# Trainium2, eight cores: a gated two-branch decoder layer, with the Ln of the denominators issued later, queries kept in zero-padded tiles of 128 rows, and the stores of branch results issued from Pool's queue

## The chip, the cores and the metric

One Trainium2 chip, all 8 cores, one program on every core (each core has its own data, no core waits for another). The metric is the device time of the slowest core in microseconds, the median of the runs shown. The profile is one further execution, read on its slowest core, core 3.

## What is computed

```python
h = rms_norm(x, norm_gain)
parts = split(h @ w_in)             # 66 column chunks of 128: q/k/v of 3 dilated groups, q/k/v of B, z_a, z_b, g_a, g_b
# mixer A: 8 heads of 64, three groups (window, dilation) = (128, 1), (512, 4), (2048, 16);
#          query t reads t - j * dilation, j = 0..128; ALiBi; q and k normalised per head;
#          the three groups are joined with weights proportional to their denominators
# mixer B: band of 128, 8 query heads, 2 kv heads, and a learned sink added to every denominator
a = o_a * silu(z_a);  b = o_b * silu(z_b)
mixed = sigmoid(g_a) * (a @ w_branch_a) + sigmoid(g_b) * (b @ w_branch_b)
y = x + mixed @ w_out
```

The prompt is 4 x 8192 tokens of 1024 features; each core takes half a sequence, 4096 tokens, and a halo of 2048 tokens before it. Besides it each core serves 16 of the 128 decode samples, and copies their key/value caches, shifted by one row, to the outputs. The last keys and values of the prompt are outputs too.

## The kernel before

**Tiling.** All tokens are handled in windows (`gw`) of 512 columns, 8 on a core, in two super-blocks `s` of 2048. Activations lie transposed, features on partitions. A projection is eight accumulated matmuls of 128 rows, 128 weight columns and 512 token columns (L1141), or for values 4 x 8 matmuls of 128 columns (L1138). A chunk of 128 outputs holds two heads of 64: head 0 in partitions 0 to 63 (`H0`), head 1 in 64 to 127 (`H1`).

**Stages.** The head and the halo (to about 268 us), mixer A (four chunks `c` of two heads, two super-blocks each), mixer B (eight windows, four chunks each), and the final stage (gates, merge, output projection and the decode samples' attention).

**One norm unit** (q or k). PE projects into one of three PSUM banks; ACT squares it (L1357, `sq`); PE sums over each head with a block matrix (L1152); ACT takes Ln and Exp(-0.5 x) (L1385, L1389, `nl`); DVE multiplies bank, gain and `nl` (L1535), writing bf16, and by that frees the bank. For a dilated query DVE writes to `sq`, and POOL copies from there into residue order (L1792), one instruction of 128 rows, into `q3T` or into one of six tiles `QR`. A plain query goes straight to `QR`.

**One attention tile** is 512 score columns of one head. PE makes the scores (L1179): the band form has three matmuls of 128, 256 and 128 columns, the dilated form four of 128. Key and query are both sliced to the 64 partitions of the head. ACT takes Exp (L1404), DVE multiplies with the mask (L1575), PE multiplies the values (L1199, "pv"), whose 128 output rows are the head's 64 result rows and its denominator repeated in the other 64. There are 512 tiles: 256 of each form; 128 of them (all band) are B's. A pv follows its score three tiles later (`LAG`). Scores, norm sums and transposes share three PSUM banks; the pv sums have one bank for each head (`UA`, `UB`).

**Finish.** For A, DVE adds the sum of the third group to the pv bank (L1582, `TT`); at the second head ACT takes Ln of the two denominators out of `TT`, two instructions of 64 rows (L1416, L1417), and this stands in ACT's queue right behind the step `fin`. For B, DVE copies the 64 result rows of the bank (L1588), and ACT takes Ln of the 64 denominator rows straight from PSUM with the sink as bias (L1429), for each head; the next pv into that bank waits for both. Then, as a step `finx`, ACT takes Exp(-x) (L1421), POOL multiplies with silu(z) (L1799) and with `TT` (A: L1805 and L1808, 64 rows each; B: L1810, 128 rows) into one of three tiles `AS`, and SP stores that to `scr_ab` (L1902) after waiting for POOL.

**Order.** `make_order` writes one list of steps which every engine's program walks through, taking its own part. Attention tiles are strewn between projections at a rate. `spread` moves ACT's second and third instructions of a unit (`rsq`, `silu2`, `silu3`, `finx`) behind other ACT steps: one queue `due`, one entry let go after each ACT step, and all of them before the sixth matmul of a unit and before most other steps:

```python
if (what == "mm" and n == 5) or (what == "post" and u.kind not in ("norm", "silu")) or what in ("kout", "piece", "send"):
    while due:
        advance()
```

**Queues.** SP issues the loads of `xT`, halo keys and values, x, and the stores of outputs and of `scr_ab`. ACT issues the bulk copies of the caches. POOL issues weights, halo stores, the cache rows of the decode part, and y. All run in the order of the list. `Region("ra")` of 32 KB a partition holds `xTh` in the halo stage, then `O3`, `q3T`, `QR`, `SZ`, `AS`, and later `WOUT` and `CT`.

## Time and profile before

| | us |
|---|---|
| median of 3 runs | 2263.51 |
| lowest, highest | 2255.23, 2271.31 |
| the profiled execution, its own time | 2244.81 |
| span of its slowest core (3) | 2243.2 |
| spans of the eight cores | 2224.5 to 2243.2 |
| mean granted clock of the cores | 0.923 to 0.928 |

The span runs from the first to the last instruction of a core. On core 3, PE is busy 1866.2 us (83% of the span), DVE 1232.4, ACT 1187.6, POOL 432.6. The granted clock is told as a part of 2.4 GHz; it has two levels in the records, 1 and 0.5. The busy time of PE is modelled for its ends, so the distance between starts is the better measure of what a matmul takes. PEld is the load of weights, which runs beside PE.

### The profile page before, as it was taken

How to read it: one execution, taken by the hardware profiler on the slowest of the kernel's cores; microseconds unless marked ns; L12 is line 12 of the kernel's file. 1: busy time of each engine (PE TensorE's matmuls, PEld its weight loads, DVE VectorE, ACT ScalarE, POOL GpSimd, SP SyncE). 2: the span in 40 equal slices, each digit the busy share in tenths (PEclk: the TensorE clock that was granted, in tenths of full speed). 3: DMA queues.
4: the chain of work that ended last, by engine and by line, in shares of the span. 5: the costliest groups of instructions: out<-in, count | busy, mean ns of one | idle time of the engine just before them, and what ended most of it. 6: DMA issues, size and time to landing. Idle time of an engine off the chain costs nothing.

```text
span 2243.2 us, 44235 instructions; the slowest of 8 cores (2224.5 to 2243.2 us)
## 1 busy us (share of the span) xinstructions
PE 1866.2 (83%) x14352; PEld 1059.9 (47%) x14352; DVE 1232.4 (55%) x1948; ACT 1187.6 (53%) x2190; POOL 432.6 (19%) x513
## 2 busy tenths in 40 slices
PE   3677676888899968988869898884887899999996
PEld 1454453554555536555445554442443445444443
DVE  3544355545455534555525556673774677667763
ACT  3544365667476745767637685785887111111110
POOL 1132102113112221121311212331223011111111
PEclk8798887999899988999979998897998999999998
DMA  7597766789857895659866688797455577666765
GB/s 177 146 219 202 143 160 136 150 171 184 183 163 154 177 200 140 172 144 207 160 151 172 167 173 188 155 167 161 141 169 135 162 212 226 203 211 200 198 181 150
DMA packets 133134, 387.66 MB, mean 173 GB/s; under 512 B 15392, under 2 KB 87600, under 8 KB 128656
## 3 DMA queue, kind: packets, MB, share of 16 engines
q10 hardware_dynamic: 5680, 178.06, 32.8%
q1 hardware_dynamic: 97024, 119.95, 19.8%
q0 software_dynamic: 30208, 86.82, 17.7%
q8 instruction: 124, 2.03, 0.4%
q14 instruction: 98, 0.80, 0.2%
HBM read 360.08 MB, written 230.06 MB: 263 GB/s over the span
## 4 chain that ended last, share of the span: by engine, by line
PE 60%; ACT 11%; issue 9%; DVE 8%; DMA 8%; ACTq 1%; another core or an unknown queue 1%; POOL 0%; DVEq 0%; SPq 0%; POOLq 0%
PE ps L1141 19%; PE ps L1252 9%; PE ps L1138 8%; PE ps L1199 6%; PE ps L1179 5%; PE ps L1271 5%; PE ps L1284 4%; PE ps L1152 2%; DMA rw<-win 2%; DMA sa<-ra 2%; ACT nl L1385 2%; DVE pt L1575 2%; DMA xT<-scr_x 2%; ACT expt L1404 2%; ACT sq L1357 1%
## 5 line engine op out<-in xcount | busy, mean ns | idle before, releaser
L1141 PE MATMUL ps<-xT,rw 128*128 128x512 bf16 x2368 | 629.3, 401 | 52.5 <-DMA xT<-scr_x 34.4
L1575 DVE TENSOR_TENSOR pt<-expt,mask 128x512 bf16<-128x512 f32 x512 | 379.1, 756 | 228.8 <-ACT expt L1404 207.7
L1141 PEld LDWEIGHTS ps<-xT,rw 128*128 128x128 bf16 x2368 | 235.7, 104 | 291.4 <-issue 100.0
L1404 ACT ACTIVATE expt<-ps 128x512 f32<-128x512 f32 x512 | 298.8, 602 | 94.2 <-PE ps L1179 87.0
L1357 ACT ACTIVATE sq<-ps 128x512 bf16<-128x512 f32 x257 | 151.4, 589 | 222.1 <-PE ps L1141 221.2
L1385 ACT ACTIVATE nl<-ps,epsS 128x512 f32<-128x512 f32 x257 | 175.8, 684 | 150.0 <-PE ps L1152 143.0
L1138 PE MATMUL ps<-rw,xT 128*128 128x128 bf16 x3328 | 224.0, 226 | 12.4 <-issue 11.0
L1138 PEld LDWEIGHTS ps<-rw,xT 128*128 128x128 bf16 x3328 | 212.7, 121 | 20.7 <-issue 14.5
L1199 PE MATMUL ps<-pt,rd 128*128 128x128 bf16 (+1 forms) x1280 | 186.7, 277 | 12.4 <-DVE pt L1575 6.5
L1792 POOL COPY ra<-sq 128x512 bf16<-128x512 bf16 x64 | 67.1, 1048 | 650.2 <-DVE sq L1535 575.7
L1179 PE MATMUL ps<-ra,rd 64*128 64x128 bf16 (+1 forms) x1280 | 157.1, 237 | 38.5 <-DVE ra L1614 25.8
L1152 PE MATMUL ps<-sq,bonesB 128*128 128x512 bf16 x257 | 99.0, 385 | 101.4 <-ACT sq L1357 98.2
L1389 ACT ACTIVATE nl<-nl 128x512 f32<-128x512 f32 x257 | 161.5, 628 | 7.7 <-ACT nl L1385 0.8
L1799 POOL TENSOR_TENSOR ld<-ld,ra 128x512 f32<-128x512 f32 x64 | 76.0, 1187 | 458.0 <-ACT ld L1421 429.0
L1252 PE MATMUL ps<-xT,rc 128*128 128x512 bf16 x640 | 151.8, 384 | 10.0 <-DVE ra L1566 5.5
L1476 ACT ACTIVATE rw<-rw 128x8 f32<-128x8 f32 x64 | 13.3, 208 | 261.1 <-DVE rw L1676 261.1
L1179 PEld LDWEIGHTS ps<-ra,rd 64*128 64x128 bf16 x1280 | 77.2, 104 | 150.6 <-issue 138.1
L1199 PEld LDWEIGHTS ps<-pt,rd 128*128 128x128 bf16 x1280 | 101.0, 109 | 71.5 <-issue 56.2
L1271 PE MATMUL ps<-rw,rb 128*128 128x512 bf16 x512 | 122.6, 383 | 6.0 <-DVE rd L1636 6.0
L1284 PE MATMUL ps<-ra,rd 128*128 128x512 bf16 x512 | 121.4, 382 | 4.5 <-DVE ld L1641 3.8
L1535 DVE SCALAR_TENSOR_TENSOR rd<-ps,qkgS,nl 128x512 bf16<-128x512 f32 (+2 forms) x90 | 65.1, 723 | 97.1 <-ACT nl L1389 96.2
L1535 DVE SCALAR_TENSOR_TENSOR sq<-ps,qkgS,nl 128x512 bf16<-128x512 f32 x64 | 48.1, 751 | 121.9 <-ACT nl L1389 121.8
(172 smaller groups left out, 2500.2 us busy)
## 6 DMA issues: line engine op xcount, KB each, us to landing
xT<-scr_x SPq DMA_DIRECT2D x40, 1024.0 KB, 10.5
sa<-ca ACTq DMA_DIRECT2D x32, 1020.0 KB, 8.9
ra<-ca POOLq DMA_DIRECT2D x48, 512.0 KB, 6.4
rw<-win POOLq DMA_DIRECT2D x72, 256.0 KB, 13.9
rb<-x SPq DMA_DIRECT2D x32, 512.0 KB, 6.1
rb<-xh SPq DMA_DIRECT2D x16, 512.0 KB, 7.5
scr_x<-xT POOLq DMA_DIRECT2D x8, 1024.0 KB, 9.3
scr_ab<-ra SPq DMA_DIRECT2D x64, 128.0 KB, 5.3
```

Of the source, the lines that this page charges most:

```text
L1138: ins = pe.matmul(bank[:, 128 * i:128 * i + 128], lhsT=x_of(u)[:, k, off:off + step * 127 + 1:step], rhs=wt[:, k, :], start=(k == 0), stop ...
L1141: ins = pe.matmul(bank[:, 0:u.ncols], lhsT=wt[:, n, :], rhs=rhs, start=(n == 0), stop=(n == 7))
L1179: ins = pe.matmul(PS[3 + u.st][:, c0:c0 + w], lhsT=kap[rows, :], rhs=qap[rows, :], start=True, stop=True)
L1199: ins = pe.matmul(o(ub), lhsT=vap[:, 0:128] if u.h == 0 else vap[:, 64:192], rhs=PT[u.t % 4][:, c0:c0 + w], start=u.first and i == 0, stop ...
L1252: ins = pe.matmul(PS[u.bank][:, :], lhsT=WG[u.j][:, n, :], rhs=xT[:, n, 512 * u.w:512 * u.w + 512], start=(n == 0), stop=(n == 7))
L1271: ins = pe.matmul(PS[4 + half][:, :], lhsT=(WPA, WPB)[half][:, k, 128 * u.j:128 * u.j + 128], rhs=AB[u.gw % 2][:, 4 * half + k, :], start= ...
L1284: ins = pe.matmul(PS[UA if u.half == 0 else UB][:, :], lhsT=MIX[u.gw % 2][:, n, 128 * u.b:128 * u.b + 128], rhs=WOUT[:, n, 512 * u.half:51 ...
L1357: act.activation(out=SQ[u.si][:, 0:u.ncols], in_=PS[u.bank][:, 0:u.ncols], func=AF.Square).then_inc(s_sq, 1)
L1385: act.activation(out=nl[:, 0:u.ncols], in_=PS[3 + u.st][:, 0:u.ncols], func=AF.Ln, bias=epsS[:, 0:1], scale=1.0).then_inc(s_ln, 1)
L1389: act.activation(out=nl[:, 0:u.ncols], in_=nl[:, 0:u.ncols], func=AF.Exp, scale=-0.5).then_inc(s_rn, 1)
L1404: act.activation(out=EXPT[u.t % 3][:, :], in_=PS[3 + u.st][:, :], func=AF.Exp, scale=0.125).then_inc(s_exp, 1)
L1575: dve.tensor_tensor(out=PT[u.t % 4][:, :].rearrange("p (a c) -> p a c", c=256), in0=EXPT[u.t % 3][:, :].rearrange("p (a c) -> p a c", c=25 ...
```

## The change

- Query tiles get two planes of 128 rows. Plane `h` holds the rows of head `h` and zeros in the other 64, which are written once (`s_qzero`). A score matmul takes all 128 partitions of the key tile and of plane `h`; the zeros take out the other head. (B's key tiles already hold their kv head in both halves.)
- So DVE writes a plain query by two instructions of 64 rows, and POOL copies a dilated one by two of 64 rows, the second after the first is done.
- The Ln of the denominators becomes a step `finl`, let go after three further ACT steps and no longer driven out by the flushes in `spread`; `finx` follows it. B works like A: DVE copies all 128 rows of the bank to `TT`, ACT takes Ln from there by two instructions of 64 rows, POOL multiplies by two of 64 rows.
- The store to `scr_ab` is issued by POOL, behind its own multiplication.
- `Region("ra")` grows to 42 KB; three small buffers of B's last keys and values move into `CT[1]`, with waits added.

```diff
-    q3T = RA.carve([128, SBT], BF16)
-    QR = RA.many(6, [128, 512], BF16)
+    q3T = RA.carve([128, 2, SBT], BF16)
+    QRA = RA.carve([128, 12, 512], BF16)
+    QR = [QRA[:, 2 * i:2 * i + 2, :] for i in range(6)]
...
+    BKF, BKO, BVO = CT[1][:, 0:512], CT[1][:, 512:640], CT[1][:, 640:768]
...
-                uq1 = norm_unit((k, CH_Q(1, c)), xfill[w], "x", 0, [(ALL, QR[q1])], q_tile=qr_tile[q1])
+                uq1 = norm_unit((k, CH_Q(1, c)), xfill[w], "x", 0, [(H0, QR[q1][H0, 0, :]), (H1, QR[q1][H1, 1, :])], q_tile=qr_tile[q1])
...
         for step in steps:
             what, u, n = step
-            if (what == "mm" and n == 5) or (what == "post" and u.kind not in ("norm", "silu")) or what in ("kout", "piece", "send"):
+            if what in ("piece", "send") or (what == "post" and u.kind in ("fload", "abl", "sstart", "merge")):
                 while due:
-                    advance()
+                    advance(0)
+            elif (what == "mm" and n == 5) or (what == "post" and u.kind not in ("norm", "silu")) or what == "kout":
+                while any(d[0] not in ("finl", "finx") for d in due):
+                    advance(next(i for i, d in enumerate(due) if d[0] not in ("finl", "finx")))
+            fins = [d[1] for d in due if d[0] in ("finl", "finx")]
+            must = u.sz_fin if what == "post" and u.kind == "silu" else fins[0] if what == "fin" and len(fins) > 1 else None
+            while any(d[1] is must for d in due):
+                advance(next(i for i, d in enumerate(due) if d[1] is must))
...
             elif what == "fin" and u.kind in ("A", "B") and u.h == 1:
-                due.append(("finx", u))
+                due.append(["finl", u, 3])
...
                 psum_free(q, u.st_old)
-                rows = H0 if u.h == 0 else H1
+                q.wait_ge(s_qzero, 4)
                 for ks, kap, qap, c0, w in u.s:
-                    ins = pe.matmul(PS[3 + u.st][:, c0:c0 + w], lhsT=kap[rows, :], rhs=qap[rows, :], start=True, stop=True)
+                    ins = pe.matmul(PS[3 + u.st][:, c0:c0 + w], lhsT=kap, rhs=qap, start=True, stop=True)
...
                         q.wait_ge(s_tta, old.q + 1)
-                        if old.kind == "B":
-                            q.wait_ge(s_ldl, old.ln + 1)
...
+                if u is first_q:
+                    q.wait_ge(s_proj, last_halo + 1)
+                    for i, R in ((0, H1), (1, H0)):
+                        dve.memset(q3T[R, i, :], 0.0).then_inc(s_qzero, 1)
+                        dve.memset(QRA[R, i:12:2, :], 0.0).then_inc(s_qzero, 1)
...
-                dve.tensor_copy(out=TT[u.ti][R, :], in_=PS[ub][R, :]).then_inc(s_tta, 1)
+                dve.tensor_copy(out=TT[u.ti][:, :], in_=PS[UA if u.h == 0 else UB][:, :]).then_inc(s_tta, 1)
...
-                    pool.tensor_copy(out=u.qdst, in_=SQ[u.si][:, :].rearrange("p (i r) -> p r i", r=u.step)).then_inc(s_qre, 1)
+                    qsrc = SQ[u.si][:, :].rearrange("p (i r) -> p r i", r=u.step)
+                    pool.tensor_copy(out=u.qdst[H0, 0], in_=qsrc[H0]).then_inc(s_qr0, 1)
+                    q.wait_ge(s_qr0, u.r + 1)
+                    pool.tensor_copy(out=u.qdst[H1, 1], in_=qsrc[H1]).then_inc(s_qre, 1)
...
                 prev = (s_asm, u.f + 1)
+                q.wait_ge(*prev)
+                pool.dma_start(out=scr_ab[u.gw, :, (0 if u.kind == "A" else 4) + u.c, :], in_=a[:, :]).then_inc(d_as[u.ai], 16)
...
-            elif what == "fin" and u.kind in ("A", "B") and u.h == 1:
-                q.wait_ge(s_asm, u.f + 1)
-                sp.dma_start(out=scr_ab[u.gw, :, (0 if u.kind == "A" else 4) + u.c, :], in_=AS[u.ai][:, :]).then_inc(d_as[u.ai], 16)
```

## Rows read from the trace of the kernel before

**Rows 1.** Windows: us; PE, PEld, DVE, ACT, POOL busy (instructions); clock; DMA; GB/s

```profile
268.00:1405.00 1137.00, 965.87 (x8140) 594.09 (x8140) 583.39 (x854) 730.74 (x1304) 219.54 (x213) 0.92 0.73 167
1405.00:1730.00 325.00, 247.71 (x1672) 120.92 (x1673) 203.54 (x341) 253.78 (x443) 92.73 (x86) 0.90 0.67 157
1730.00:2243.00 513.00, 483.64 (x3005) 232.34 (x3003) 335.12 (x603) 84.07 (x192) 71.55 (x131) 0.98 0.65 193
...
1560.00:1700.00 140.00, 117.93 (x812) 58.21 (x810) 98.32 (x159) 121.42 (x215) 40.73 (x32) 0.99 0.52 155
```

**Rows 2.** Chain of waits by line, mixer A (268 to 1405), then B

```profile
by line: PE ps L1141 27.9%; PE ps L1138 12.4%; PE ps L1199 10.0%; PE ps L1179 9.2%; issue 9.1%; DMA xT<-scr_x 3.3%; PE ps L1152 3.2%; another core or an unknown queue 2.7%; ACT nl L1385 2.3%; DVE pt L1575 2.1%; ACT ld L1417 1.6%; ACT nl L13
...
by line: PE ps L1141 17.3%; issue 13.7%; DMA sa<-ra 13.1%; ACT expt L1404 6.8%; PE ps L1199 6.0%; PE ps L1179 5.7%; DVE pt L1575 4.1%; ACT sq L1357 3.2%; ACT ld L1429 3.0%; ACT nl L1375 2.4%; DVE rd L1535 2.3%; ACT nl L1385 2.3%; PE ps L115
```

**Rows 3.** Who waited for whom, A's stretch, then B's; total, times, longest us

```profile
PE ps L1152 <- ACT sq L1357: 57.3, 29, 5.5
PE ps L1141 <- DMA xT<-scr_x: 34.4, 3, 17.5
...
ACT ld L1416 <- DVE tt L1582: 58.0, 32, 3.7
...
PE ps L1179 <- DVE ra L1614: 25.8, 2, 25.5
```

**Rows 4.** Timeline of PE in B (start us, us, what, count)

```profile
1599.64 0.38 PE L1141 MATMUL ps<-xT,rw 128*128 128x512 bf16 x1
...
1599.95 0.39 PE L1179 MATMUL ps<-ra,rd 64*128 64x128 bf16 x3
...
1600.27 0.39 PE L1199 MATMUL ps<-pt,rd 128*128 128x256 bf16 x3
...
1600.60 0.39 PE L1179 MATMUL ps<-ra,rd 64*128 64x128 bf16 x3
...
1600.92 0.39 PE L1199 MATMUL ps<-pt,rd 128*128 128x256 bf16 x3
...
1601.15 1.50 PE L1138 MATMUL ps<-rw,xT 128*128 128x128 bf16 x24
```

**Rows 5.** Timeline of PE in A

```profile
809.02 0.38 PE L1152 MATMUL ps<-sq,bonesB 128*128 128x512 bf16 x1
...
809.24 0.59 PE L1141 MATMUL ps<-xT,rw 128*128 128x512 bf16 x2
...
809.76 0.41 PE L1179 MATMUL ps<-ra,rd 64*128 64x128 bf16 x4
...
810.11 0.40 PE L1199 MATMUL ps<-pt,rd 128*128 128x256 bf16 x3
```

**Rows 6.** Groups by form: busy us, mean ns of one, idle before

```profile
L1179 PE MATMUL ps<-ra,rd 64*128 64x128 bf16 x1024 | 156.9, 226 | 38.5 <-DVE ra L1614 25.8 <-ACT expt L1404 10.1 <-ACT rb L1399 1.5
L1179 PE MATMUL ps<-ra,rd 64*128 64x256 bf16 x256 | 72.0, 281 | 0.0
L1792 POOL COPY ra<-sq 128x512 bf16<-128x512 bf16 x64 | 67.1, 1048 | 650.2 <-DVE sq L1535 575.7 <-PE ps L1141 72.9 <-POOL ra L1808 0.6
L1179 PE MATMUL ps<-ra,rc 64*128 64x128 bf16 x512 | 58.8, 237 | 2.5 <-issue 2.4
L1284 PEld LDWEIGHTS ps<-ra,rd 128*128 128x128 bf16 x512 | 49.3, 98 | 62.1 <-issue 7.6
L1808 POOL TENSOR_TENSOR ra<-tt,ld 64x512 bf16<-64x512 f32 x32 | 47.5, 1483 | 4.6
L1810 POOL TENSOR_TENSOR ra<-tt,ld 128x512 bf16<-128x512 f32 x32 | 41.6, 1300 | 9.1 <-POOL ld L1799 9.1
L1832 POOL DMA_DIRECT2D y<-ld x32 | 17.4, 544 | 209.3 <-DVE ld L1641 209.3
L1535 DVE SCALAR_TENSOR_TENSOR rd<-ps,qkgS,nl 64x512 bf16<-64x512 f32 x16 | 12.0, 750 | 8.4 <-ACT nl L1389 8.2
L1540 DVE COPY rd<-rd 64x512 bf16<-64x512 bf16 x8 | 2.4, 304 | 0.8
```

More of the change, by code:

```diff
@@ L758, in build_program @@
                 kv = c // 2
-                band_tiles(after, c, h, ks[kv], vs[kv], kps[kv], vps[kv], [uq], QR[qi], True, fins[h])
+                band_tiles(after, c, h, ks[kv], vs[kv], kps[kv], vps[kv], [uq], QR[qi][:, h, :], True, fins[h])
             qr_tile[qi] = fins[1].t_last = len(A) - 1
@@ L921, in has_act, with advance @@
             return u.kind in ("norm", "silu") or (u.kind == "v" and u.vout is not None)
-        return what in ("score", "kout") or (what == "fin" and (u.kind != "A" or u.h == 1))
+        return what in ("score", "kout") or (what == "fin" and u.kind == "ev3")
     def spread(steps):
         out, due = [], []
-        def advance():
-            what, u = due.pop(0)
+        after = {"silu2": "silu3", "finl": "finx"}
+        def advance(i):
+            what, u, k = due.pop(i)
             out.append((what, u, 0))
-            if what == "silu2":
-                due.append(("silu3", u))
+            if what in after:
+                due.append([after[what], u, 1])
@@ new lines, in spread @@
+            fins = [d[1] for d in due if d[0] in ("finl", "finx")]
+            must = u.sz_fin if what == "post" and u.kind == "silu" else fins[0] if what == "fin" and len(fins) > 1 else None
+            while any(d[1] is must for d in due):
+                advance(next(i for i, d in enumerate(due) if d[1] is must))
+            out.append(step)
+            if has_act(what, u):
+                for d in due:
+                    d[2] -= 1
+                ready = [i for i, d in enumerate(due) if d[2] <= 0]
+                if ready:
+                    advance(ready[0])
@@ L1082, in build_program @@
     NX = count["xld"]
+    first_q = next(u for u in M if u.kind == "norm" and u.step)
+    last_halo = max(u.p for u in M[:n_halo] if u.kind in ("norm", "v"))
     last_sproj = max(u.p for u in M if u.kind == "sproj")
```

87 lines of the change are left out of this document (34 added, 53 removed).

## The prediction, made before the changed kernel was run

> **What bounds the kernel now.** I read the windows by stage first [rows 1], then the chain of waits of A and of B [rows 2], who waited for whom [rows 3], and last the timeline of PE, start by start [rows 4, 5].
>
> The windows say that PE is the fullest engine nearly everywhere: 966 of 1137 us in A and 484 of 513 in the final stage. In A, ACT follows with 731 us (64%) and DVE with 583. B is another case: in its undisturbed part, 1560 to 1700, ACT is busy 121 of 140 us (87%), and PE 118 (84%) [rows 1]. So in A time taken from PE is time taken from the kernel, as long as no second limit comes up. In B it is so only until ACT is full.
>
> The chain agrees. In A it runs through PE's matmuls (28 + 12 + 10 + 9 + 3%), and 9.1% of it is "issue": PE waited for nothing that the profile shows. That is 0.091 x 1137 = 103 us. In B "issue" is 13.7%, 44 us [rows 2].
>
> The timeline shows what that is. A matmul of 512 columns is followed after 0.22 us by the next one (809.02 to 809.24) [rows 5], but by a score only after 0.31 (1599.64 to 1599.95) [rows 4]. A pv tile, 512 columns in all, hands over to a projection after 0.23 us (1600.92 to 1601.15), but to a score after 0.33 (1600.27 to 1600.60). A score tile, also 512 columns, hands over to pv after 0.32 to 0.33 us [rows 4], and in the dilated form after 0.35 (809.76 to 810.11) [rows 5]. Three changes of instruction group cost nothing, and both edges of a score tile cost 0.09 to 0.10 us each. What sets the score apart is that it alone uses 64 of the 128 rows. I take it that passing between 64-row and 128-row matmuls costs about 0.10 us each time, and 0.19 to 0.20 us a tile.
>
> **The change part by part.**
>
> *Scores of 128 rows.* 1024 + 512 matmuls of 128 columns and 256 of 256 [rows 6]: the band form has two and one in a tile, the dilated form four of 128, so there are 256 + (1536 - 512)/4 = 512 tiles, 384 in A, 128 in B. The number and columns of the matmuls stay. Both edges of each tile go: 384 x 0.195 = 75 us in A, 128 x 0.195 = 25 us in B. In A the chain's "issue" (103 us) is large enough to hold all 75, so these gaps do end last there. But what is now hidden under them comes up: PE waits for ACT's square 57 us already (29 times) [rows 3], and a shorter tile covers less of it. I count three quarters, 57 us; the ends are a third (25) and all (75). In B, ACT has 19 us of idle time in 140 [rows 1], so at most 13% can go before it is full, and it never gets quite full. I count 9 of the 25 us; ends 0 and 25. Sum 66; ends 25 and 100.
>
> *Ln later.* In A, ACT stands at L1416 for 58.0 us in 32 waits for DVE's sum [rows 3], with the next tile's Exp behind it; L1417 has 1.6% of A's chain, 18 us [rows 2]. Three ACT steps later the sum is long done. The work is the same, two instructions of 64 rows. In B the two Ln leave the way of the next pv into that bank (L1429 has 3.0% of B's chain, 10 us [rows 2]); what is late next there is ACT itself, which has as much to do as before. I count half of the 28 us, 14; ends 0 and 45.
>
> *Zeroing.* Four memsets of 64 rows, 2 x (2048 + 3072) columns, stand once in DVE's queue ahead of the first query of A, and the first score waits for them. The nearest row is the 64-row bf16 copy, 304 ns for 512 columns [rows 6]: 20 x 0.304 = 6 us. At the 750 ns of the 512 columns out of PSUM it would be 15. Part of it lies beside projections; I count 4; ends 0 and 15.
>
> *Queries written in halves.* 64 plain queries (32 in A, 32 in B) get a second DVE instruction of 750 ns [rows 6]: 24 us more in A, where DVE is busy 51%, and 24 in B, where it is busy 63% [rows 1]. It delays the release of a projection bank by 0.75 us, and the masks queued behind it. Three banks cover most. If it were bare it would be 48 us; I count 5.
>
> *POOL.* 64 copies of 1048 ns become two each of the same 512 columns, at most +67 us. B's 32 multiplications (1300 ns) become two of 64 rows at about 1300 and 1483, +48 us. 64 stores at some 544 ns, the price of a y store, +35 us [rows 6]. POOL's 312 us in A and B [rows 1] become some 460 of 1462, so it does not become the bound. Its delay counts: a copied query is ready 1.05 us later, or up to 1.05 + 0.55 + the second wait if a finish stands ahead of it. PE's waits in A name POOL not once, and q units are listed well ahead of their tiles. So I count 0; bare, it would be 64 x 1.05 = 67 us.
>
> *Stores off SP.* SP no longer stands behind POOL before it issues the next `xT` and halo loads. PE's stalls for `xT` (34.4 us, three times, longest 17.5 [rows 3]) come where a chunk's last outputs are stored and DMA is full, not from that wait. I expect them to stay, and the shorter stage to push the same bytes into less time (DMA share 0.73 [rows 1]): 5 us lost; ends 5 gained and 15 lost. The stall of 25.8 us in B on a row store [rows 3] stays too.
>
> *Final stage and halo.* Same work; 0.
>
> Sum: -57 - 9 - 14 + 4 + 5 + 0 + 5 = -66 us on the profiled execution's 2244.8, a factor of 0.9706. The median shown is 2263.5, 0.8% above the profiled execution; by the same factor it comes to 2197 us.
>
> **A rule that speaks against it.** In A's and B's score tiles the weights of each matmul are other than those of the one before; the starts still follow each other by the columns alone, as 0.33 us for 512 columns and one edge shows [rows 4]. The same holds where all 128 rows are used: three matmuls of pv with three value blocks take 0.23 us [rows 4]. The Trainium skill, TensorE: Matmul & The Clock Gate, section "Part 3: Packing small matmuls — row/col tiling", says that a load of weights runs beside matmuls in flight only when its row group is another one. By that rule the full-height score would lay its loads bare, as in the rival below; the trace's pv tiles speak against it, and the sum goes by them.
>
> **The rivals.**
>
> 1. *ACT takes over* (0.20). With PE's gaps gone PE waits for squares and Exps instead: of the 75 us in A only a third comes (25), in B nothing, the Ln gives 14, the costs stay: -25 - 14 + 14 = -25 us, 2238. For it: the 57.3 us of waits for ACT, and 87% in B. Against: ACT is at 64% in A.
>
> 2. *The gap doesn't come from the rows* (0.06). If it belongs to the change of bank or to a semaphore wait, it stays; then only Ln and the costs are left, -14 + 14 = 0, 2263. Against: the step from norm sum to projection changes bank and weights and costs nothing [rows 5].
>
> 3. *Slower: bare weight loads* (0.06). A 128-row load takes 98 ns [rows 6]. If it can't run beside a score matmul as it does beside the others, 1792 matmuls x 0.098 = 176 us come on against 100 that go, and ACT and the Ln do not matter then: +76 us plus the 14 of costs, less 14: 2244.8 + 76, by the same scaling 2340. It decides from 100/1792 = 56 ns bare per matmul. Against: pv, whose loads are of that size and shape, shows none.
>
> 4. *More than counted* (0.10). All 100 us of gaps, all of the Ln's chain share (28), costs 14, and with a denser PE less time at the lower clock: A's mean clock is 0.92, so 2 x 0.08 x 1137 = 182 us lie at 1.2 GHz, and a fifth less of it gives 18: -132, 2130.
>
> My forecast has 0.58. It and rival 4 are faster by over 1%, and most of rival 1 too (2238 is 1.1% less; I give it 0.15 of its 0.20). About 1% is what a measurement of this kernel can tell from no change. So faster 0.83, within 1% 0.11, slower 0.06. The likeliest case's own range is 2165 to 2230. The range of 8 in 10 takes in rival 1 and leaves out rival 4's far end: 2150 to 2248.
>
> **What would show it.** Right: in the changed timeline a score tile follows a 512-column matmul after 0.22 us and hands over after 0.22 to 0.25; PEld rows of scores show 128 rows at 98 ns; A shrinks from 1137 to about 1075 us and B from 325 to about 310; ACT's wait for L1582 is gone; PE's wait for squares grows from 57 us. ACT is busy over 87% in B. The final stage stays at 513. Wrong: edges of 0.31 still there (rival 2); starts of score matmuls 0.1 us or more apart (rival 3); PE waiting at scores for POOL's copies, or A unchanged with PE at under 80%.

## The result, and the profile of the changed kernel

| | before | after |
|---|---|---|
| median of the runs (15 each, same chip) | 2263.51 us | 2282.48 us |
| lowest | 2252.20 | 2273.45 |
| ratio, 95% interval | | 1.008 (1.0057 to 1.0102) |
| the profiled execution, span of its slowest core | 2243.2 (core 3) | 2276.7 (core 4) |

The change made the kernel 0.8% slower; 2197 was predicted, and the range ended at 2248. Some executions of every kernel are slower by some per cent, with a lower granted clock on the cores of one die or both; the medians count them, and the ratios leave them out. The profiled execution of before lies below all its 15 timed runs, so two traces set side by side overstate the loss (33 us of span against 19 of medians). The ratios carry the verdicts, and the traces show where the time is.

Windows by stage of the changed kernel: A from 20 us after the first score to the last sum, then B, then the rest (columns as in [rows 1]).

```profile
278.00:1382.00 1104.00, 871.62 (x8018) 609.89 (x8137) 613.65 (x888) 728.67 (x1303) 294.53 (x304) 0.92 0.79 172
1382.00:1742.00 360.00, 250.88 (x1643) 143.89 (x1667) 230.88 (x369) 247.54 (x438) 148.12 (x142) 0.84 0.63 144
1742.00:2276.00 534.00, 485.28 (x2956) 233.94 (x3011) 337.46 (x606) 87.84 (x198) 80.85 (x139) 0.96 0.65 184
```

A is 33 us shorter. PE's busy time in it is 94 us lower (some 13 of them, an estimate, only because 119 matmul records are missing: 8018 against 8137 loads), so PE's idle time there rose by about 50 to 60. B, for which 310 us had been expected, takes 360. The stage ahead of A grew by 10 us, the final stage by 21.

These lines set one slowest core against another, and core 3 of before was the longest of its eight in A. The medians of all eight cores of each trace are steadier. They are cut at the first score, A's last sum (the step `fin`) and the last score:

| us, median of eight cores | first score at | A | B | last score to end |
|---|---|---|---|---|
| before | 247 | 1137 | 325 | 525 |
| after | 258 | 1114 | 353 | 539 |

So the change took 23 us or more out of A (before's one profile is short there, as the timed runs say) and put 11 in front of it, 28 into B and 14 into the final stage.

Look at PE and the clock in B: PE is busy as long as before (251 against 248 us) although the padding takes some 20 us out of it; the clock fell from 0.90 to 0.84 [rows 1].

PE's timeline in B, to be laid beside [rows 4]:

```profile
1613.71 0.38 PE L1182 MATMUL ps<-ra,rd 128*128 128x128 bf16 x3
1613.93 0.38 PE L1200 MATMUL ps<-pt,rd 128*128 128x256 bf16 x3
1614.15 0.38 PE L1182 MATMUL ps<-ra,rd 128*128 128x128 bf16 x3
1614.37 0.38 PE L1200 MATMUL ps<-pt,rd 128*128 128x256 bf16 x3
...
1615.04 0.38 PE L1144 MATMUL ps<-xT,rw 128*128 128x512 bf16 x1
```

Every hand-over (from the start of one group of matmuls to the start of the next) is 0.22 us here; the 0.10 us at each edge of a score tile are gone, in both directions. These gaps belonged to the 64 rows, as the prediction took it (the expectations below call them drains). The loads and matmuls of the score line:

```profile
L1182 PEld LDWEIGHTS ps<-ra,rd x1280: 95/98/233, 323.1 to 1736.7; 128*128 128x128 bf16 x183
L1182 PE MATMUL ps<-ra,rd x1280: 216/219/421, 323.3 to 1736.8; 128*128 128x128 bf16 x165, 128*128 128x256 bf16 x18
L1182 PEld LDWEIGHTS ps<-ra,rc x512: 141/149/167, 259.7 to 1292.7; 128*128 128x128 bf16 x171
...
1614.10 0.21 PEld L1182 LDWEIGHTS ps<-ra,rd 128*128 128x128 bf16 x3
...
722.70 0.41 PE L1182 MATMUL ps<-ra,rc 128*128 128x128 bf16 x4
722.95 0.39 PE L1200 MATMUL ps<-pt,rc 128*128 128x128 bf16 x4
```

1280 loads take 98 ns each (median), as foreseen. The records of three of them span 0.21 us together, beside three matmuls that hand over after 0.22 us: no load is laid bare there. The other 512 loads, of keys that lie in `rc`, take 149 ns, and four of them leave a hand-over of 0.25 us (722.70 to 722.95), so some 0.03 us of such a tile stay.

Who waited for whom, first A, then B of the changed kernel, and last two lines of B of the kernel before:

```profile
PE ps L1144 <- DMA xT<-scr_x: 43.6, 3, 18.8
PE ps L1164 <- DVE rb L1539: 20.7, 17, 2.9
PE ps L1209 <- DVE rb L1498: 19.7, 4, 6.1
PE ps L1200 <- DVE pt L1579: 14.6, 11, 4.9
...
DVE ra L1539 <- ACT nl L1390: 75.5, 23, 5.0
...
PE ps L1200 <- DVE tt L1591: 47.6, 22, 9.8
...
ACT ld L1422 <- DVE tt L1591: 16.8, 7, 5.2
...
DVE ra L1535 <- ACT nl L1389: 35.6, 21, 2.8
...
PE ps L1199 <- DVE tt L1588: 4.5, 6, 1.0
```

In A, PE's waits for squares did not grow: they fell from 57.3 us to 17.1 (8.8 before norm sums, 8.3 before projections). In B two waits grew: PE stands 22 times at a pv for VectorE's copy of the bank (L1591), 47.6 us instead of 4.5, and VectorE stands at norms (L1539) for ScalarE's `nl`, 75.5 us instead of 35.6. That ScalarE's Ln waits for the copy is new, but small, 16.8 us in 7 waits. The timeline shows all three in one group of B:

```profile
1529.46 0.72 ACT L1422 ACTIVATE ld<-tt,skW 64x512 f32<-64x512 f32 x1 [2.57 <-DVE tt L1591]
...
1530.21 0.72 ACT L1423 ACTIVATE ld<-tt,skW 64x512 f32<-64x512 f32 x1
...
1531.02 0.63 ACT L1427 ACTIVATE ld<-ld 128x512 f32<-128x512 f32 x1
...
1531.56 0.67 ACT L1386 ACTIVATE nl<-ps,epsS 128x512 f32<-128x512 f32 x1
...
1533.40 1.52 DVE L1539 SCALAR_TENSOR_TENSOR ra<-ps,qkgS,nl 64x512 bf16<-64x512 f32 x2 [2.30 <-ACT nl L1390]
...
1536.54 0.69 DVE L1591 COPY tt<-ps 128x512 f32<-128x512 f32 x1
...
1537.52 0.51 PE L1200 MATMUL ps<-pt,rd 128*128 128x256 bf16 x3 [2.56 <-DVE tt L1591]
```

ScalarE waits 2.57 us for the copy, then does Ln, Ln, Exp of the finish in one block, and only then the norm's Ln. VectorE stands 2.30 us for that norm, the next bank's copy comes behind it in order, and PE waits 2.56 us for the copy. So each engine waits for one that waits for another.

### The profile page after: what moved, and what is told of

Read it like the earlier page. It is cut to its first block, busy times and chain, and to the rows that moved or that the text cites. A ratio compares the mean times of both kernels' runs of the same rounds, so it can differ in the third digit from the quotient of the medians.

```text
span 2276.7 us, 44124 instructions; the slowest of 8 cores (2233.0 to 2276.7 us)
## 1 busy us (share of the span) xinstructions
PE 1776.0 (78%) x14138; PEld 1100.5 (48%) x14352; DVE 1300.8 (57%) x2016; ACT 1182.5 (52%) x2188; POOL 576.9 (25%) x673
## 4 chain that ended last, share of the span: by engine, by line
PE 50%; ACT 12%; issue 12%; DMA 11%; DVE 9%; another core or an unknown queue 2%; SPq 2%; ACTq 1%; POOL 1%; DVEq 0%; POOLq 0%
PE ps L1144 16%; PE ps L1253 9%; PE ps L1141 7%; DMA rw<-win 5%; PE ps L1272 4%; PE ps L1284 3%; PE ps L1200 3%; PE ps L1182 3%; DMA scr_ab<-ra 2%; ACT expt L1405 2%; ACT nl L1386 2%; DVE pt L1579 2%; ACT nl L1390 2%; PE ps L1155 2%
## 5 line engine op out<-in xcount | busy, mean ns | idle before, releaser
L1144 PE MATMUL ps<-xT,rw 128*128 128x512 bf16 x2254 | 618.2, 407 | 93.7 <-DMA xT<-scr_x 43.6
L1579 DVE TENSOR_TENSOR pt<-expt,mask 128x512 bf16<-128x512 f32 x512 | 394.0, 785 | 225.1 <-ACT expt L1405 212.9
L1200 PE MATMUL ps<-pt,rd 128*128 128x128 bf16 (+1 forms) x1280 | 186.8, 277 | 62.8 <-DVE tt L1591 47.6
L1796 POOL COPY ra<-sq 64x512 bf16<-64x512 bf16 x64 | 66.2, 1034 | 591.4 <-DVE sq L1539 494.9
L1539 DVE SCALAR_TENSOR_TENSOR ra<-ps,qkgS,nl 64x512 bf16<-64x512 f32 (+1 forms) x129 | 96.7, 750 | 152.2 <-ACT nl L1390 140.5
L1182 PE MATMUL ps<-ra,rd 128*128 128x128 bf16 (+1 forms) x1280 | 159.1, 243 | 29.7 <-ACT expt L1405 16.4
L1805 POOL TENSOR_TENSOR ld<-ld,ra 128x512 f32<-128x512 f32 x64 | 74.5, 1164 | 335.1 <-ACT ld L1427 334.4
L1200 PEld LDWEIGHTS ps<-pt,rd 128*128 128x128 bf16 x1280 | 118.9, 112 | 77.9 <-issue 68.1
L1182 PEld LDWEIGHTS ps<-ra,rd 128*128 128x128 bf16 x1280 | 107.7, 111 | 87.7 <-issue 51.5
L1539 DVE SCALAR_TENSOR_TENSOR rd<-ps,qkgS,nl 128x512 bf16<-128x512 f32 (+2 forms) x90 | 64.9, 723 | 105.2 <-ACT nl L1390 104.5
L1155 PE MATMUL ps<-sq,bonesB 128*128 128x512 bf16 (+1 forms) x219 | 86.4, 394 | 45.1 <-ACT sq L1357 40.9
## 6 DMA issues: line engine op xcount, KB each, us to landing
xT<-scr_x SPq DMA_DIRECT2D x40, 1024.0 KB, 16.3
```

The source lines that it names most:

```text
L1144: ins = pe.matmul(bank[:, 0:u.ncols], lhsT=wt[:, n, :], rhs=rhs, start=(n == 0), stop=(n == 7))
L1182: ins = pe.matmul(PS[3 + u.st][:, c0:c0 + w], lhsT=kap, rhs=qap, start=True, stop=True)
L1200: ins = pe.matmul(o(ub), lhsT=vap[:, 0:128] if u.h == 0 else vap[:, 64:192], rhs=PT[u.t % 4][:, c0:c0 + w], start=u.first and i == 0, stop ...
L1539: ins = dve.scalar_tensor_tensor(out=dst, in0=bank[rows, 0:nc_], scalar=qkgS[rows, u.gcol:u.gcol + 1], in1=nl[rows, 0:nc_], op0=ALU.mult, ...
L1579: dve.tensor_tensor(out=PT[u.t % 4][:, :].rearrange("p (a c) -> p a c", c=256), in0=EXPT[u.t % 3][:, :].rearrange("p (a c) -> p a c", c=25 ...
```

## The experiments

All ratios are to the kernel before, run on the same chip in the same series, five rounds each, with a 95% interval. Stage times that are called medians are read on all eight cores, as in the table above. A's length differs by up to 27 us between single executions of kernels that time the same (before 1137, split_only 1150, store_only 1164), so only B, the stage ahead of A and the final stage are compared closely.

### One part at a time

**Padding alone** (the change's query tiles, score matmuls, memsets and Pool copies; Ln and stores as before).

```diff
+                        dve.memset(q3T[R, i, :], 0.0).then_inc(s_qzero, 1)
+                        dve.memset(QRA[R, i:12:2, :], 0.0).then_inc(s_qzero, 1)
...
+                    ins = pe.matmul(..., lhsT=kap, rhs=qap, start=True, stop=True)
```

> Padded queries alone (two planes, split copies, zeroing), finish and stores as before. Theory F (the loss sits in the new finish: Ln of both kinds handled alike, three ACT instructions in a block, one TT tile per head): this kernel has the gain without the loss, 30 to 60 us under before (ratio 0.973 to 0.987), B's stretch under 330 us. Theory P (padding itself gives nothing in the end, because the freed time becomes waits for ACT and more time at the lower clock): ratio 0.995 to 1.01. Theory S (the loss sits in POOL's queue with the stores): also under before, by 20 to 40 us.

Measured: 2244.63 us, 0.9917 (0.9885 to 0.995): 19 us faster, not 57 + 9, and between the ranges of theories F and P. The zeroing stands on the path to the first score, which starts at 257 us instead of 247 (medians). Its rows, and PE's wait for the query behind it (window 200 to 277 us):

```profile
L1530 DVE MEMSET ra<- 64x3072 bf16 x2 | 5.2, 2618 | 1.2 <-issue 0.6 <-ACT nl L1391 0.6
L1529 DVE MEMSET ra<- 64x2048 bf16 x2 | 3.5, 1765 | 2.1 <-ACT nl L1391 1.6 <-issue 0.5
```
```profile
PE ps L1142 <- DVE sq L1543: 10.5, 1, 10.5
```

B gained nothing (median 326 us against 325). PE's wait for VectorE's copy of the bank grew there:

```profile
PE ps L1200 <- DVE tt L1596: 25.1, 19, 1.6
```

It was 4.5 us before, and the 21 us more are as much as the busy time that the gaps took in B (full_rows, below). Both parts of the padding bring it: the queries in halves alone 15.3 us (split_only), the gaps taken out alone 12.3 (full_rows).

**Later Ln alone** (`spread`, the steps `finl` and `finx`, B's new finish; stores issued by SP at `finx`).

```diff
-                due.append(("finx", u))
+                due.append(["finl", u, 3])
...
-            elif what == "fin" and u.kind in ("A", "B") and u.h == 1:
+            elif what == "finx":
                 q.wait_ge(s_asm, u.f + 1)
                 sp.dma_start(out=scr_ab[...], in_=AS[u.ai][:, :])...
```

> The later Ln and the new finish of B alone; queries of 64 rows as before, stores still issued by SP, at the step of the multiplication. Theory F: slower than before by 20 to 50 us (ratio 1.01 to 1.022), nearly all of it in B, with PE waiting at pv for DVE's copy of the bank. Theories P and S: within 0.5% of before, or a little faster through A's missing wait for the sum (58 us of ACT's idle time).

Measured: 2316.17 us, 1.023 (1.0193 to 1.0268). The part costed at -14 us costs 52, a little more than theory F's 20 to 50. Stage B of its slowest core:

```profile
1407.00:1781.00 374.00, 272.40 (x1658) 130.86 (x1684) 222.90 (x341) 248.89 (x441) 134.26 (x114) 0.84 0.57 136
```

374 us against 325 [rows 1]. By the medians of eight cores B takes 364 us against 325, and the final stage 536 against 525: B has most of the loss, and the final stage some 11 us. In this B, PE waits 33.9 us in 19 times for VectorE's copy (4.5 in 6 before), VectorE 81.8 us for `nl` (35.6), and the Ln 18.2 us in 8 times for the copy:

```profile
PE ps L1199 <- DVE tt L1583: 33.9, 19, 3.2
...
DVE ra L1531 <- ACT nl L1388: 81.8, 22, 6.2
...
ACT ld L1420 <- DVE tt L1583: 18.2, 8, 4.3
```

**Stores alone**

```diff
-                sp.dma_start(out=scr_ab[...], in_=AS[u.ai][:, :]).then_inc(d_as[u.ai], 16)
+                pool.dma_start(out=scr_ab[...], in_=a[:, :]).then_inc(d_as[u.ai], 16)
```

> Only the 64 stores of branch results move from SP's queue to POOL's. Theory S: slower by 10 to 30 us, with weight loads landing later (19.5 us median in the changed kernel against 13.9). Theories F and P: ratio 0.995 to 1.005.

Measured: 2265.71 us, 1.0008 (0.9986 to 1.003): nothing.

**Padding and later Ln, stores on SP** (the change without its third part: the first two diffs together).

> The changed kernel with its stores back on SP, issued at the step of the multiplication. Theory S: 10 to 30 us faster than the changed kernel, so ratio 0.995 to 1.003 to before. Theories F and P: as the changed kernel, ratio 1.004 to 1.012.

Measured: 2301.11 us, 1.0177 (1.0143 to 1.0211), slower than any of the theories had it. The whole change is at 1.008, so with the later finish the stores on Pool are worth 1%, though alone they are worth nothing. SP's wait in this kernel (280 to 1740 us), and a wait of VectorE in B with PE's behind it:

```profile
SPq L43 <- POOL ra L1813: 620.1, 48, 45.8
...
DVE ra L1617 <- DMA sa<-ra: 29.1, 1, 29.1
...
PE ps L1182 <- DVE ra L1617: 28.7, 2, 28.1
```

In the changed kernel SP has no wait for Pool, and the other two waits are gone as well, but for 2 us, on all eight cores. `sa<-ra` is the store of a decode row, which SP issues; PE's stall on it is the one of 25.8 us in [rows 3]. B is 14 us shorter in the changed kernel (medians, 353 against 367), which is most of what the stores on Pool are worth there. The loads of `xT` do not land sooner (median 16.3 us against 16.1). With the stores alone on Pool the stall is gone too (1.3 us at PE are left), and yet the kernel gains nothing; why was not found.

**Queries in halves alone** (two VectorE instructions and two Pool copies for a query, 64-row scores).

```diff
-"x", 0, [(ALL, QR[q1])]
+"x", 0, [(H0, QR[q1][H0, :]), (H1, QR[q1][H1, :])]
...
+                    pool.tensor_copy(out=u.qdst[H0], in_=qsrc[H0]).then_inc(s_qr0, 1)
+                    q.wait_ge(s_qr0, u.r + 1)
+                    pool.tensor_copy(out=u.qdst[H1], in_=qsrc[H1]).then_inc(s_qre, 1)
```

> Scores of 64 rows as before; only the writing of queries is split, two DVE instructions for a plain one, two copies of 64 rows on POOL for a dilated one. Theory D (the second instructions of DVE and POOL eat what the gaps give back): slower by 15 to 40 us, ratio 1.007 to 1.018. Theory W (the freed time turns into waits whatever DVE does, because the same transfers and ACT set the pace): within 0.4%, 0.997 to 1.004.

Measured: 2254.14 us, 1.0003 (0.9976 to 1.0029). Costed at 5 with an end of 48; Pool's second copy at 0 with an end of 67. Together they are 0, as theory W said.

### Why the later Ln costs

**B's new finish in the old order of steps** (copies of 128 rows, a tile for each head, two multiplications, both Ln out of `TT` right behind the second head's `fin`, and no pv waits for a Ln; the lines below show the place of the Ln).

```diff
             out.append(step)
+            if what == "fin" and u.kind in ("A", "B") and u.h == 1:
+                out.append(("finl", u, 0))
```

> B's new finish alone, in the old order of steps: DVE copies all 128 rows, Ln of both heads out of SBUF at the second head's step, one TT tile for each head, two multiplications on POOL. Stores by SP as before. Theory F1 (what it does costs: tiles held twice as long, POOL's second multiplication, Ln waiting for DVE): slower by 20 to 45 us, ratio 1.009 to 1.02. Theory F2 (the new order of ACT's queue costs): within 0.4%.

Measured: 2333.43 us, 1.0325 (1.0262 to 1.0387), 73 us slower and worse than with the new order (1.023; B's median is 392 us against 364). B of its slowest core:

```profile
1393.00:1798.00 405.00, 284.54 (x1681) 133.54 (x1679) 210.44 (x343) 254.92 (x444) 130.05 (x114) 0.81 0.51 126
```

**The new order with B's old Ln** (`spread` as in the change, one clause kept, B's Ln at `fin` from PSUM).

```diff
-        return what in ("score", "kout") or (what == "fin" and u.kind == "ev3")
+        return what in ("score", "kout") or (what == "fin" and u.kind != "A")
```

> The new order of steps alone: A's Ln and everybody's Exp and multiplication are let go later and no longer driven out by the flushes; B's Ln still from PSUM at each head; stores by SP at the step of the multiplication. Theory F2: slower by 20 to 45 us, ratio 1.009 to 1.02. Theory F1: within 0.5%, or faster by up to 15 us through A.

Measured: 2268.8 us, 1.0077 (1.005 to 1.0105): the order alone costs 17 us, less than theory F2's 20 and more than theory F1's 0.5%. In B (1386 to 1726) PE's wait for VectorE's copy rises from 4.5 us, though here no Ln waits for it:

```profile
PE ps L1211 <- DVE tt L1600: 22.5, 16, 2.4
```

A's share of this order is a gain (a_late, below, 0.9967), so B's share costs more, about 25 us (1.0077 against 0.9967). The traces show 16 of them: B's median is 334 us against 325, the final stage's 532 against 525.

**Two tiles and two multiplications, Ln still from PSUM**

```diff
-                    if u.h == 0:
-                        u.ti, u.ti_old = rTT.take(u)
+                    u.ti, u.ti_old = rTT.take(u)
...
-                    pool.tensor_tensor(out=a[:, :], in0=TT[u.ti][:, :], in1=ld[:, :], op=ALU.mult).then_inc(s_asm, 1)
+                pool.tensor_tensor(out=a[H0, :], in0=TT[u.other.ti][H0, :], in1=ld[H0, :], ...)
+                pool.tensor_tensor(out=a[H1, :], in0=TT[u.ti][H1, :], in1=ld[H1, :], ...)
```

> The kernel before, with one thing of the new finish of B: each head of a group of B has a TT tile of its own and Pool multiplies in two halves, as A does; the Ln still reads PSUM. It is the control for ln_tt. Theory (the loss in B comes from Ln waiting for VectorE's copy): within 5 us of before. Rival (the ring of four TT tiles, of which a group now takes two, and Pool's second multiplication hold VectorE's copies): 20 to 70 us slower, all in B.

Measured: 2281.26 us, 1.0067 (1.0041 to 1.0094): 15 us slower. The theory said within 5, the rival 20 to 70; neither held. Two 64-row multiplications and two tiles a group have a price of their own, and the two were not parted. B is 8 us longer (medians, 333 against 325), the final stage 6.

**The same, and each Ln reads the copy, at its old place** (and the next pv no longer waits for the Ln)

```diff
-                dve.tensor_copy(out=TT[u.ti][R, :], in_=PS[ub][R, :]).then_inc(s_tta, 1)
+                dve.tensor_copy(out=TT[u.ti][:, :], in_=PS[ub][:, :]).then_inc(s_tta, 1)
-                q.wait_ge(s_pv, u.t + 1)
+                q.wait_ge(s_tta, u.q + 1)
-                act.activation(out=ld[R, :], in_=PS[ub][X, :], func=AF.Ln, ...)
+                act.activation(out=ld[R, :], in_=TT[u.ti][X, :], func=AF.Ln, ...)
```

> twotile, and VectorE copies the whole bank (128 rows at the same width) and each head's Ln reads that copy instead of PSUM, at its old place in ScalarE's order, so it waits for the copy where it waited for the pv matmuls. Theory: ScalarE, in order, stands at Ln until VectorE has come to the copy behind its masks and norms; the Exp of the next scores and the squares stand behind it; B loses 30 to 70 us (the finish of finb_only cost 71 in B). Rival: only the two Ln in one block at the second head cost, then this is within 10 us of twotile, or faster, since the bank is free before Ln.

Measured: 2361.13 us, 1.0444 (1.0408 to 1.0479): 85 us on top of its control, more than the 30 to 70 expected. B (1410 to 1843), the window and two waits:

```profile
1410.00:1843.00 433.00, 290.68 (x1673) 132.95 (x1674) 213.16 (x341) 253.66 (x443) 132.43 (x117) 0.79 0.47 118
```
```profile
ACT ld L1425 <- DVE tt L1584: 118.2, 62, 6.1
...
PE ps L1151 <- ACT sq L1353: 69.2, 21, 5.5
```

So a Ln that reads the copy costs 85 us by itself at its old place; B alone grows by 71 (medians, 404 against 333). ScalarE stands 118 us in 62 waits for a copy that VectorE makes in 0.68 us but only after its masks and norms; the squares stand behind those Ln in ScalarE's order, and PE stands 69 us for them. That a pv waits for the copy alone, as the change wanted, was worth less than the wait that it put in front of ScalarE, the engine that B had least room on (87% in [rows 1]).

In the change itself this wait is mostly avoided by the later place (16.8 us are left, 18.2 in late_only), and the later place has its own price. If the parts add, which no run shows, late_only's 52 us are 7 gained in A, about 25 for B's finish in the new order, 15 for two tiles and two multiplications, and about 19 for the Ln that reads the copy.

**A's Ln later alone** (B as before).

```diff
-                due.append(("finx", u))
+                due.append(["finl", u, 3] if u.kind == "A" else ["finx", u, 1])
```

> The kernel before, with A's finish alone later: the two Ln of a group of A three steps after the sum, then Exp, with the rule that the silu of the same buffer comes after it; B's steps and the order around them as before. Theory: the wait of the Ln for VectorE's sum (58 us in A) goes, and since what stands behind it on ScalarE is mostly ready by then, little of it comes back: 0 to 6 us faster. By the term of the prediction it would be 14 us faster. The step order that served A and B together cost 17 us with B's Ln untouched; if that was B's share (its stage grew by 11 us, A's shrank by 4), this run has no loss in B.

Measured: 2258.83 us, 0.9967 (0.9941 to 0.9992). The waits of the Ln for VectorE's sum (58.0 us in 32, [rows 3]) are gone, and about 7 of the 58 us come out (6 by the medians). PE's wait for squares in A fell with them, from 57.3 us to 13.7, and that too brought no more.

### Where the gaps' time went

**Five of the six query tiles zeroed at the kernel's start**

```diff
         dve.memset(onesB[:, :], 1.0).then_inc(s_mset, 1)
+        for i, R in ((0, H1), (1, H0)):
+            dve.memset(QRA[R, i + 2:12:2, :], 0.0).then_inc(s_qzero, 1)
```

> Padded queries alone, with five of the six query tiles laid behind the halo's x and zeroed at the kernel's start, so that some 4 us of memsets are left in front of the first query instead of 9. If those memsets stand bare before PE (10.45 us of wait in the kernel with padding alone), the first score comes 5 to 7 us earlier and the time is 4 to 7 us under that kernel's (ratio 0.987 to 0.991 to before). If they were covered, no difference (0.9917).

Measured: 2226.27 us against 2255.18, 0.9872 (0.9826 to 0.9918). PE's wait ahead of A falls from 10.5 us to 5.1, and the first score starts at 251 us instead of 257 (medians). The kernel gains 29 us where padding alone gained 19; the two intervals overlap, and the traces show 6 of the 10 us.

**The gaps taken out and nothing put in** (so that every score is the sum over both heads)

```diff
-                    ins = pe.matmul(..., lhsT=kap[rows, :], rhs=qap[rows, :], start=True, stop=True)
+                    ins = pe.matmul(..., lhsT=kap, rhs=qap, start=True, stop=True)
```

> The kernel before with one change: a score matmul uses all 128 rows of keys and queries, without any padding. Each score is then the sum over both heads (that part is computed otherwise). Nothing is zeroed, no query is written in halves, no second copy on Pool: only the passing between 64-row and 128-row matmuls goes. Theory A (the waits that take the drains' place are the norm's chain itself): 15 to 30 us faster than before, like the padding's 19 to 29. Theory B (the padding's gain is eaten by what the padding adds: queries in halves on VectorE, two Pool copies, zeroing, which cost nothing alone but do once PE has no slack): 50 to 75 us faster than before.

Measured: 2220.5 us against 2246.07, 0.988 (0.9846 to 0.9915): 27 us. This is the upper end of what any padding can give in this order of steps, and pad_early is at it. The windows of A and B, and PE's first wait in A:

```profile
267.00:1366.00 1099.00, 895.18 (x8126) 618.31 (x8123) 579.95 (x850) 723.96 (x1298) 219.27 (x212) 0.91 0.77 172
1366.00:1694.00 328.00, 226.32 (x1676) 131.65 (x1675) 205.22 (x341) 253.30 (x443) 92.95 (x86) 0.90 0.74 155
```
```profile
PE ps L1152 <- ACT sq L1356: 74.9, 39, 5.6
```

In A, PE's busy time falls by 71 us (966 to 895) and in B by 21 (248 to 226): the count of the gaps, 75 and 25, was nearly right. A's window is 38 us shorter on the slowest core and 27 by the medians (1110 against 1137), B's not at all (324 against 325). On the slowest core A's idle time rises by 33 us (171 to 204), and PE's longer wait for squares is 18 of them (57.3 to 74.9, 39 times instead of 29).

The chain of waits of A shows what the prediction's reading of "issue" was worth:

```profile
by line: PE ps L1141 21.5%; DMA xT<-scr_x 11.6%; PE ps L1138 11.3%; issue 10.7%; PE ps L1198 5.2%; PE ps L1178 4.5%; SPq L1901 2.7%; ACT nl L1384 2.7%; PE ps L1152 2.5%; DVE pt L1574 2.2%; ACT expt L1403 2.1%; ACT nl L1388 2.1%; ACT sq L135
```

The gaps are gone, and "issue" is still 10.7%, 118 us, where it was 103 [rows 2]: it did not stand for them.

**Without the copies of the caches**, before and padded.

```diff
-                act.dma_start(out=RCOPY[u][1], in_=RCOPY[u][0]).then_inc(d_bulk, 16)
```

> The kernel before without the copies of the old cache rows into the two cache outputs, which ScalarE's queue issues all along (that part of the result is left out). It is the base line of the next kernel. Theory: in the kernel before the drains at the edges of 64-row and 128-row matmuls are paid while other waits are short, and with the padding the time they gave back was met by the arrival of x tiles and weights (waits for xT stayed at 52 us, the mean busy share of the DMA engines was 0.77 to 0.78 in A). If DMA traffic matters at all, this kernel is 20 to 60 us faster than before, and the waits for xT fall from 34 us to under 15. If A hangs by the chain through ScalarE and the squares instead, this is within 10 us of before.

> The padding alone, without the copies of the old cache rows (left out as in the run beside it). To be read against nobulk_base. Theory DMA: with the traffic thinned, the padding is worth what the count of the drains says, some 60 us, instead of the 20 that it was worth with the copies. Theory chain: the gain stays at 15 to 25 us, since what takes the place of the drains is PE's wait for the squares and for the Exp of the scores, and the lower granted clock, none of which the copies touch.

Measured: 2147.99 us, 0.9499 (0.947 to 0.9529), and 2124.65 us, 0.9404 (0.9375 to 0.9433). The copies are worth 113 us, about twice the upper end of the expected 20 to 60. The padding is worth 23 us here, with no wait for `xT` left; so traffic does not eat it. Windows of A and the wait for squares, first of the unpadded kernel (266 to 1332; waits 280 to 1340), then of the padded one (277 to 1313):

```profile
266.00:1332.00 1066.00, 946.91 (x8060) 586.77 (x8059) 578.91 (x842) 721.73 (x1291) 217.87 (x212) 0.94 0.25 67
```
```profile
PE ps L1152 <- ACT sq L1357: 56.3, 28, 5.2
```
```profile
277.00:1313.00 1036.00, 884.60 (x8055) 613.72 (x8052) 606.02 (x875) 718.77 (x1290) 274.33 (x271) 0.92 0.28 69
```
```profile
PE ps L1153 <- ACT sq L1358: 76.9, 38, 5.3
```

The exchange can be read here without the transfers: 62 us of PE's busy time go, 30 us of A go, and of the 32 us of new idle time 21 are the wait for squares.

**A shorter Ln in the norm**, before and padded.

```diff
-                act.activation(out=nl[:, 0:u.ncols], in_=PS[3 + u.st][:, 0:u.ncols], func=AF.Ln, ...)
+                nln = u.ncols if u.n < 8 else min(u.ncols, 128)
+                act.activation(out=nl[:, 0:nln], in_=PS[3 + u.st][:, 0:nln], func=AF.Ln, ...)
```

> The kernel before, with less work on ScalarE at one place: from the ninth norm on, its Ln reads 128 of the 512 columns (the other columns of the norm keep an old value, so those queries and keys are scaled wrongly). About 0.4 us less for each of some 185 norms of A, 75 us of the 731 us that ScalarE is busy there; squares and Exp of the scores stand behind these Ln in its order. Base line of the next kernel. Theory chain (PE waits for ScalarE's squares, ScalarE's queue is what the time hangs by beside PE): 15 to 50 us faster than before, the wait for squares (55 us) falls to under 35. Rival (PE alone sets A, the squares are a fixed latency): within 8 us.

> The padding alone with the same shorter Ln. To be read against ln_base. Theory chain: with ScalarE's load lowered, the time of the drains comes through and the padding is worth 35 to 60 us instead of 20. Rival (the waits that take the drains' place are latencies of one projection through ScalarE and VectorE whatever the load): again 15 to 28 us.

Measured: 2247.37 us, 0.9926 (0.9908 to 0.9944), and 2222.3 us, 0.9816 (0.9796 to 0.9837). The shorter Ln is worth 17 us, in the theory's band (15 to 50) but at its low end; the padding on top of it 25 us, where the theory said 35 to 60. So the theory that ScalarE's load eats the gain falls, as far as this Ln is its load.

**The norm sum two matmuls later, with early zeroing**

```diff
-                if n == 5:
+                if n == 7:
                     order += [("norm", v, 0) for v in later]
```

> Padding with early zeroing, and the ones-matmul that sums the squares of a norm stands two weight steps later in PE's order (behind the eighth instead of the sixth matmul of the next projection, 0.44 us later). Theory: in the padded kernel PE stands for the squares some 77 us in A without the cache copies, 42 to 69 with them, in about 35 waits of 2 us; 0.44 us off each is 10 to 15 us less waiting, 5 to 15 us faster than padding with early zeroing (0.987 of before), so 0.980 to 0.985. Rival: the norm's own chain (Ln, Exp, then VectorE's norm that frees the bank) becomes later by as much and PE waits there: no change or slower.

Measured: 2249.42 us, 0.993 (0.9909 to 0.9951), 13 us slower than pad_early's 0.9872, where 5 to 15 faster was expected; the two intervals just overlap, so no gain is shown and a loss is likely. The waits for squares did fall (70.5 us in 35 to 59.1 in 27, both 280 to 1340 us), and others rose, as the rival said (after pad_early, first line, then norm7_pe):

```profile
PE ps L1162 <- DVE rb L1545: 13.1, 15, 1.3
```
```profile
PE ps L1162 <- DVE rb L1545: 21.1, 19, 1.8
```

**The parts that gain, together**: padding with early zeroing and A's Ln later.

> Padding with early zeroing and A's finish alone later; B's finish and the stores on SP as before. It puts together the two parts that were faster alone: 0.987 and 0.997 of before. Theory: the two are independent, 0.982 to 0.986. Rival: with the drains gone ScalarE's later Ln and Exp fall before squares on which PE then waits: 0.987 to 0.992.

Measured: 2225.4 us against 2246.07, 0.9847 (0.9791 to 0.9903). It is the fastest form that computes the whole; the interval doesn't part it from pad_early.

## Why the prediction was wrong, step by step

- *Ln later, "-14; ends 0 and 45"*: this step failed, and it alone turned the sign. Measured +52. "In B the two Ln leave the way of the next pv into that bank" missed that the pv still waits for VectorE's copy and that the copy comes later: PE's wait for it rose from 4.5 us to 33.9. "What is late next there is ACT itself, which has as much to do as before" named the right engine and counted its work, not its order and its waits. Three costs came in its place. B's finish in the new order costs about 25 us (order_only against a_late), with VectorE waiting longer for `nl`. A tile and a multiplication for each head cost 15 (twotile); the tiles are in no term, and the multiplications stood under POOL at 0. And a Ln that reads a copy waits for VectorE: 85 us at its old place (ln_tt), about 19 at the later one, an estimate by subtraction. The lower end was put at 0 without a reason that excludes a loss. For A the mechanism held (the wait went), and its worth was 7 us.
- *Padding, "-57 - 9"*: the mechanism, the place and the count of gaps are shown (71 + 21 us of PE's time; 0.22 us hand-overs), but the term was mis-sized. "I count three quarters" should have been a third in A and nothing in B: the gaps alone are worth 27 us of 92. The reason given for the discount, the wait for squares, is a part of it in A (18 of 33 us of new idle time in full_rows), and in the changed kernel it is not that at all: these waits were to grow from 57 us and fell to 17. In B it is PE's wait for VectorE's copy (4.5 us before, 25.1 in pad_only), which the prediction had nowhere. The argument that "issue" with 103 us of the chain is "large enough to hold all 75" was wrong: with the gaps taken out it is 118 us.
- *Zeroing, "+4; ends 0 and 15"*: about 10 (the first score at 257 to 258 us instead of 247); within its ends. The two sizes took 1.77 and 2.62 us each, 8.8 in all.
- *Halves +5, POOL 0*: 0 together for the queries (split_only); B's second multiplication, also under POOL at 0, is part of twotile's 15.
- *Stores, "+5; ends 5 gained and 15 lost"*: 0 alone; with the later finish a gain of 1%, some 22 us and outside its ends. "The stall of 25.8 us in B on a row store stays too" was wrong: it is gone in the changed kernel and in store_only.
- *Final stage, "0"*: it is 21 us longer on the slowest core of after and 14 by the medians (539 against 525). late_only has 11 of them and pad_only none, so it goes with the later finish; through what was not found.
- Rival 1 had the padding's size (-25) and B's nothing, but not its cause: a ScalarE relieved of its Ln gave the padding nothing more. Rival 2 is refuted by the gaps that went with the 64 rows. Rival 3, the slower one, is refuted by 0.22 us for three loads and three matmuls. (A sentence of the Trainium skill, TensorE: Matmul & The Clock Gate, section "Part 3: Packing small matmuls — row/col tiling", lets a load run beside matmuls only in another row group, which would have laid these loads bare; the trace of after disagrees, with 98 ns a load and 0.22 us a tile. Another sentence of the same section also lets a load into the background weight buffer run ahead, and with that one the trace is in line.) No rival was the one that came.

The parts alone sum to -19 + 52 + 2 = +35 us, padding and later Ln together are at +40, and the whole is at +18; the stores' 1% beside the later Ln makes the difference.

**What stays open.** What exactly takes the place of the gaps in A: not the cache traffic, not the part of ScalarE's load that the shorter Ln took away, not the padding's extra instructions. What is left, and was argued only, is the order of the steps, in which each projection waits for square, sum, Ln, Exp and norm of one before it through three banks. Moving the norm sum alone brought nothing; more banks or another order weren't tried. Why the new order of B's finish makes VectorE's copies late is read from the waits, and no run took that order apart.

## What to carry to other kernels

Time taken out of the busiest engine comes out only up to the next wait. Here, where PE already waited 29 times for another engine in the same loop, a third came out; measure the removal bare, as full_rows did, before building for it. An edit that moves an instruction's input from a producer's output to a copy made by another in-order engine adds a wait: list what stands in front of the copy there, and what stands behind the reader here. Letting the reader come later avoids that wait and changes what comes behind it, so it is to be priced as a change of its own. Price each part of a change alone: padding with early zeroing, with or without A's later Ln, is 1.3 to 1.5% faster, where the whole is 0.8% slower.

## What the runs showed of the hardware

- With more waiting PE's clock is lower, and its matmuls take longer. B's matmul records in before, ln_tt and finb_only are as many (1672, 1673, 1681), and PE's busy time for them is 248, 291 and 285 us at a mean granted clock of 0.90, 0.79 and 0.81. So of the 108 us by which ln_tt's B is longer, 43 are longer matmuls, more of them at 1.2 instead of 2.4 GHz; the other 65 are waiting.
- Passing between 64-row and 128-row matmuls costs PE 92 us in 512 tiles (71 + 21 of busy time in full_rows), 0.09 us for each of 1024 edges.
- The copies of the caches cost 113 us of 2261 (0.9499), though no engine computes on them; the load of `xT` lands in 10.5 us with them (median, before) and in 6.0 without:

```profile
xT<-scr_x SPq DMA_DIRECT2D x40, 1024.0 KB, 10.5
...
xT<-scr_x SPq DMA_DIRECT2D x40, 1024.0 KB, 6.0
```
